# The causal mask of a prompt attention, added by VectorE in place of a TensorE product

**Trace summary.** One profiled execution on the slowest core, in us unless ns is written; L12 is line 12 of the kernel. 1 busy time (PEld: TensorE's weight loads), 2 busy tenths in 40 slices (PEclk: granted clock), 3 DMA queues, 4 the chain that ended last, 5 costly groups with the idle time before them and its releaser, 6 DMA issues.

```text
span 1570.2 us, 23732 instructions
## 1 busy us (share of the span) xinstructions
PE 1499.0 (95%) x9757; PEld 1341.4 (85%) x9757; DVE 681.3 (43%) x1475; ACT 429.6 (27%) x926; POOL 394.9 (25%) x295
## 2 busy tenths in 40 slices
PE   5899878999889999989999999999999999999998
PEld 4699766666567666669999999999999999999997
DVE  4473756566344343345763323232232323323245
ACT  4331445555423333322331020201102011020144
POOL 1232402222321111050206060512406033060400
PEclk9999999999989999989999999999999999999999
DMA  9511132332353444423003030200203012030102
GB/s 350 212 48 56 51 120 78 118 99 97 133 222 126 164 155 162 149 81 128 28 1 108 1 108 1 80 28 23 86 1 95 14 42 67 1 94 14 41 1 115
DMA packets 92442, 137.18 MB, mean 87 GB/s; under 512 B 13707, under 2 KB 64855, under 8 KB 88103
## 3 DMA queue, kind: packets, MB, share of 16 engines
q1 hardware_dynamic: 82229, 93.37, 18.2%
q0 software_dynamic: 5760, 37.75, 6.7%
q10 hardware_dynamic: 4346, 4.54, 0.9%
HBM read 121.98 MB, written 13.79 MB: 86 GB/s over the span
## 4 chain that ended last, share of the span: by engine, by line
PE 87%; DVE 5%; issue 3%; ACT 2%; POOLq 1%; DMA 1%; ACTq 0%; POOL 0%; DVEq 0%
PE psa L1199 24%; PE psa L1213 24%; PE psa L1177 6%; PE psa L1049 4%; PE psa L1076 4%; PE psa L1116 3%; PE psa L780 3%; PE psa L797 3%; PE psa L920 2%; PE psa L958 2%; PE psa L1079 2%; POOLq L146 1%; PE psa L941 1%; PE psa L381 1%; PE psa L1100 1%
## 5 line engine op out<-in xcount | busy, mean ns | idle before, releaser
L1199 PE MATMUL psa<-hhi,wr 128*128 128x384 f32 (+1 forms) x1536 | 374.5, 326 | 0.0
L1199 PEld LDWEIGHTS psa<-hhi,wr 128*128 128x128 f32 x1536 | 270.7, 188 | 0.1
L1213 PE MATMUL psa<-g_hi,wd_hi 128*128 128x384 f32 (+1 forms) x768 | 251.2, 327 | 0.0
L1199 PE MATMUL psa<-hlo,wr 128*128 128x384 f32 (+1 forms) x768 | 250.3, 326 | 0.0
L1213 PE MATMUL psa<-g_hi,wd_lo 128*128 128x384 f32 (+1 forms) x768 | 250.3, 326 | 0.0
L1213 PE MATMUL psa<-g_lo,wd_hi 128*128 128x384 f32 (+1 forms) x768 | 250.2, 326 | 0.0
L1628 ACT ACTIVATE g_relu<-psa 128x384 f32<-128x384 f32 (+1 forms) x96 | 45.6, 475 | 600.7 <-PE psa L1199 600.7
L2114 DVE SCALAR_TENSOR_TENSOR xT<-psa,modT,xT 128x384 f32<-128x384 f32 (+1 forms) x216 | 123.2, 571 | 191.4 <-PE psa L1213 160.9
L562 POOL TENSOR_SCALAR wr<-wraw 128x1024 fp32r<-128x1024 f32 x34 | 36.5, 1074 | 560.6 <-PE psa L1199 490.6
L2179 DVE TENSOR_TENSOR psa<-psa,g_relu 128x384 f32<-128x384 f32 (+1 forms) x96 | 52.2, 544 | 261.2 <-ACT g_relu L1628 261.2
L1199 PEld LDWEIGHTS psa<-hlo,wr 128*128 128x128 f32 x768 | 144.1, 188 | 0.1
(11 more groups left out here) (325 smaller groups left out, 2497.1 us busy)
## 6 DMA issues: line engine op xcount, KB each, us to landing
wmod<-in_w_mod SPq DMA_DIRECT2D x8, 2048.0 KB, 7.9
wraw<-in_w_up SPq DMA_DIRECT2D x32, 512.0 KB
wraw<-in_w_down SPq DMA_DIRECT2D x32, 512.0 KB
wm<-in_w_mod SPq DMA_DIRECT2D x4, 2048.0 KB, 20.1
x_scr<-xT SPq DMA_DIRECT2D x1, 4352.0 KB, 17.2
wraw<-in_w_out SPq DMA_DIRECT2D x8, 512.0 KB
out_y_p<-yst SPq DMA_DIRECT2D x8, 512.0 KB, 2.7
xstage<-in_x_prompt SPq DMA_DIRECT2D x3, 1024.0 KB, 10.6
```

What stands on the lines that cost most here:

```text
L1199: mm = pe.matmul(out[:, :N], w[:, c * P:c * P + P], x[:, c, c0:c0 + N], start=(c == 0 and q == 0), stop=(c == KD - 1 and q == 2))
L1213: mm = pe.matmul(out[:, :N], w[:, c, n * P:n * P + P], x[:, c, c0:c0 + N], start=(c == 0 and q == 0), stop=(c == FG - 1 and q == 2))
```

**Starting point.**

| | before |
|---|---|
| measured, median of 3 runs | 1570.06 us (1569.62 to 1572.92) |
| the profiled execution, its own time | 1572.01 us |
| its span in the profile | 1570.2 us |
| granted TensorE clock, mean | 0.984 of full speed |
| the attention stage, 229.0 to 417.5 us | 188.5 us |
| in it: TensorE busy | 177.81 us |
| in it: VectorE busy | 115.81 us |
| in it: ScalarE busy | 102.63 us |
| in it: GpSimd busy | 50.89 us |
| in it: granted clock | 0.97 |

**Task.**

```python
def one_block(args):
    qn_b, qr_b, blk = args
    s = (jnp.einsum('bqhd,bkhd->bhqk', qn_b, k_nope)
         + jnp.einsum('bqhr,bkr->bhqk', qr_b, k_rope)).astype(jnp.float32) * SOFTMAX_SCALE
    qpos = blk * Q_BLOCK + jnp.arange(Q_BLOCK)
    s = jnp.where(qpos[:, None] >= kpos[None, :], s, NEG_INF)
    p = jax.nn.softmax(s, axis=-1).astype(v.dtype)
    return jnp.einsum('bhqk,bkhd->bqhd', p, v)
```

**Change tried.** The product of identity and mask is left out. The last score product now closes the accumulation and releases the tile. VectorE, once the scores are there, adds the 128x128 mask to the last 128 columns of the scores in PSUM, waits until that has finished, and then takes the maximum as before. The two fp32r copies of identity and mask give way to one fp32 copy of the mask.

```diff
     ident = sm("ident", [P, P])
-    ident_r = sm("ident_r", [P, P], F32R)
-    mask_r = sm("mask_r", [P, P], F32R)
+    mask = sm("mask", [P, P])
...
                 for q, (a, x) in enumerate(products(qT_hi, qT_lo, kT_hi, kT_lo)):
-                    pe.matmul(psa[:, at0 + k0:at0 + k1], a[:, u, t * P:t * P + P], x[:, hh % 4, k0:k1],
-                              start=(q == 0), stop=(q == 2 and k1 < n))
-            pe.matmul(psa[:, at0 + n - P:at0 + n], ident_r[:, :], mask_r[:, :], start=False, stop=True)\
-              .then_inc(sem("s_mm"), 1)
+                    mm = pe.matmul(psa[:, at0 + k0:at0 + k1], a[:, u, t * P:t * P + P], x[:, hh % 4, k0:k1],
+                                   start=(q == 0), stop=(q == 2))
+            mm.then_inc(sem("s_mm"), 1)
...
-        v.tensor_copy(ident_r[:, :], cst[:, K_ID:K_ID + P])
-        v.tensor_copy(mask_r[:, :], cst[:, K_MASK:K_MASK + P])
+        v.tensor_copy(mask[:, :], cst[:, K_MASK:K_MASK + P])
...
             v.wait_ge(sem("s_mm"), i + 1)
             if i >= 4:
                 v.wait_ge(sem("exp"), i - 3)
+            last = psa[:, 2048 + 1024 * (i % 2) + n - P:2048 + 1024 * (i % 2) + n]
+            chain(tt(last, last, mask[:, :], ALU.add))
             v.reduce_max(nmx[:, i % 4:i % 4 + 1], psa[:, 2048 + 1024 * (i % 2):2048 + 1024 * (i % 2) + n], axis=AX_X, negate=True)\
              .then_inc(sem("neg"), 1)
```

**Estimate beforehand.** By busy time TensorE bounds the stage (177.81 of 188.5 us), with a VectorE-ScalarE loop in each head's second half. Additions of 13 us less 3.8 us of products leave about 9 us: 1579 us, 0.6% slower, range 1571 to 1587.

**Outcome.** New time over old: 1.0111, so slower.

| | before | after |
|---|---|---|
| median, first series | 1570.23 us (4 runs, 1569.62 to 1572.92) | 1588.57 us (4 runs, 1583.09 to 1592.52) |
| ratio, first series | | 1.0111, 95% interval 1.0074 to 1.0148 |
| median, second series, other runs | 1572.13 us (30 runs: 29 from 1569.01 to 1581.78, one of 1874.05) | 1584.93 us (9 runs, 1583.58 to 1588.06) |
| ratio, second series | | 1.0079, 95% interval 1.0058 to 1.0100 |
| span of the profiled execution | 1570.2 us | 1581.0 us |

The account below looks back on a forecast made before the run.

Parts of the forecast that it names:

- The loop as the place of the cost: Second half of each head, VectorE and ScalarE alternating: additions before the last five tiles' maxima count, 5 x 0.32 x 8 = 13 us.
- The first three tiles hide theirs: First three tiles of a head: TensorE leads and VectorE waits for it, so the additions there are hidden.
- The products' 3.8 us come back: 64 mask products removed from TensorE, 0.06 us each: 3.8 us at most, only where TensorE sets the pace.
- The strongest way to the other side: TensorE's queue paces throughout, slack meets its idle 0.29 us, all products' time returns: 1566 us; faster by over 0.2%: 0.07.

**Why the prediction was right in its direction and too low in its size.**

The main cause: the additions stand in a chain, VectorE's maximum to ScalarE's exponential to VectorE's next work, that TensorE has to wait for. Five of the eight additions of a head lie on it, 0.34 us each. With the addition put in and the product kept, a head took 24.95 us against 23.23, and 8 x 1.72 = 13.8 us is the greater part of the stage's +15.18 us.

- **The loop as the place of the cost, 13 us: right.** The prediction counted the maxima of the last five tiles of a head at 0.32 us. With the addition in tiles t = 1, 2, 3 alone a head took 0.27 us longer (t = 3), with it in 4, 5, 6, 7 and 0 alone 1.34 us (four of the five). That of t = 3 counts in a way that the prediction didn't name: it stands ahead of the sum `cat` that TensorE waits for before it turns the next queries, a wait of 0.92 us with the change and 0.38 before. The addition itself took 296 ns on average, and 0.32 to 0.34 us from its start to the maximum's. The Trainium skill, in "VectorE: DVE Perf Modes", section on the TRN2 errata, gives (N + 151) / 0.96 ns for an fp32 `tensor_tensor` add, compared there with measurements at 512 and 2048 elements; an estimate from it for 128 elements is 291 ns. The trace agrees, with 296 ns.
- **The first three tiles hide theirs: right.** With the additions in 4, 5, 6, 7 and 0, the 0.33 us of t = 0 were gone by the maximum of t = 1, which waits for TensorE.
- **The products' 3.8 us come back: wrong, and this is the step that failed.** The prediction said that they count only where TensorE sets the pace, had just found that it does so in three tiles of eight, and still took all 64 off. Between the kernel with product and addition and the change a head differs by 0.13 us, 1 us in eight heads; with both left out a head gained 0.14 us. TensorE's busy share, 177 of 186.5 us, misleads here: the 64 products fill 15.7 us of records, they hold TensorE for 3.8 us by the prediction's 0.06 us from one start to the next, and their absence shortened the stage by 1.68 us. The Trainium skill warns in "Perfetto Trace Analysis", section "Identifying the Most-Contended Engine", that matmul busy time is no good measure of how near TensorE is to its limit; this trace agrees, with 1.68 us for 15.7 us of records.
- **A term that wasn't in the sum: TensorE at half clock.** Longer waits for VectorE came with more time at a granted clock of 0.50 inside the stage, some 20 us in place of 10. In the trace of the change it moved the maximum of t = 2 in the second head by 1.26 us and those of t = 1 and t = 2 in the seventh by 1.15 and 0.32 us, where these tiles move by -0.07, -0.05 and -0.07 us in other heads: 2.9 us (the kernel before had some half clock in its second head too, and this is the difference). That the waits cause it was tried with idle products in one gap of each head, and not settled.
- **The sum, by these sizes:** 13.8 - 1.0 + 2.9 = 15.7 us, worked out from one head times eight; the stage measured +15.18 us, as the heads are not all alike (the fifth loses 0.35 us more than this and the eighth 0.9 us less). The prediction had 13 - 3.8 = 9, for 1579 us, and its range ended at 1587. So of the 6 us that the stage lacks in it, 2.8 are the products, 2.9 the clock and 0.8 the additions, less those 0.5. The first measurement was 1588.57 us, a second series 1584.93. What sets these two apart isn't shown: the stage was traced in two executions, of 1583.09 and 1583.58 us, and took 201.7 us in both.
- **The strongest way to the other side,** TensorE's queue as the pace throughout and 1566 us, did not happen: without the mask altogether, product and addition, the stage was only 1.68 us shorter.

**What to carry to other kernels.**

Before work is moved from the busiest engine to one with room, ask tile by tile which engine is waited for: the work taken away pays only in tiles where the first leads, the work added costs in those where the second does, and one tile can't be counted on both sides. A busy share of 95% on TensorE and 61% on VectorE did not tell this; the brackets of the timeline, who waited for whom at the end of each head, did. Where executions scatter by more than a term is worth, the period of the repeated unit in a trace tells the terms apart to 0.1 us.

**What the runs showed of the hardware.**

In the change the granted clock fell to 0.50 (1.2 GHz) in the middle of the stage, behind waits of TensorE of 0.89 to 2.1 us. It did not fall behind every such wait: at the ends of the second and the fourth head TensorE stood idle for 0.89 us, and of the fifth for 0.99 us, and went on at 1.00. Two traces of the same kernel had their falls in the same places. What a fall cost depended on where it lay. With the change, half clock from 244 to 251 us, in the first head, shows no cost: each of the last four maxima falls another 0.33 us behind that of before, as in the kernel with the addition in t = 4, 5, 6, 7 and 0 alone, which ran this stretch at 1.00; in the second and the seventh head it cost 1.7 and 1.6 us against the kernel with idle products in the gap, which had none there. The largest step, 3.7 us, came in the second head of the kernel with the addition in t = 4, 5, 6, 7 and 0 alone. And a product of 128x128 that has 245 ns in its record gave back 0.06 to 0.07 us where it was left out, in the tiles where it gave back anything.
